# The first four blocks of u as slabs, with other buffers, orders and engines around them

### What does this kernel compute?

```python
h = rms_norm(x, pre_norm)
u_ssm, g_ssm, xc, bc, cc, g_conv, r_ssm, r_conv = split(h @ w_in)
y = gelu(s5_ssm(u_ssm, ...))          # diagonal complex state space model over all earlier positions
y = y * sigmoid(y @ w_glu + b_glu) * silu(g_ssm)
z = bc * causal_dwconv(cc * xc, conv_w) * silu(g_conv)
merged = sigmoid(r_ssm) * (y @ w_ssm_out) + sigmoid(r_conv) * (z @ w_conv_out)
x = x + rms_norm(merged @ w_o, post_norm)
x = x + rms_norm((p @ w_ple) * sigmoid(x @ w_ple_gate), ple_norm)
```

### What was edited?

Blocks 0 to 3 of x come as four slabs (`xs`), each with two of the eight k for all four blocks, and alternate with the four units of weights `wu`; for each k TensorE does the hi by hi products of the four blocks, then the lo by hi, then the hi by lo. The first half slab comes in one DMA with the small columns (gain, taps, state parameters), and the first half of the weights comes from ScalarE's queue. The fill matmuls before the first product go from 16 to 22. The rows of x, whose squares ScalarE sums, get six buffers instead of two. The gain on h (hx) moves from VectorE to ScalarE, in eight pieces. V is combined for the first eight pairs of groups once their four V are out, and then for the second eight. TensorE does six g_conv units instead of five ahead of the powers, the scan outputs are placed later in its queue, and VectorE's and ScalarE's pieces are put in another order, in the tables and around the convolution.

```diff
-    units = [("x", 0), ("wu", 0), ("x", 1)] + [("wu", i) for i in range(1, KD // 2)]
-    units += [("x", b) for b in range(2, NPRIOR + 1)]
+    units = [(name, i) for i in range(KD // 2) for name in ("xs", "wu")]
+    units += [("x", b) for b in range(SLAB_BLOCKS, NPRIOR + 1)]
...
-    SQ_RING = 2
-    WARM_UP, IN_WAIT = 16, 3
+    SQ_RING = 6
+    WARM_UP, IN_WAIT = 22, 3
...
-    PIECES = [(("x", 0), 0), (("wu", 0), 0), (("wu", 0), 1), (("x", 1), 0), (("wu", 1), 0), (("wu", 1), 1),
-              (("x", 0), 1), (("x", 1), 1), (("wu", 2), 0), (("wu", 2), 1), (("wu", 3), 0), (("wu", 3), 1)]
-    PIECES += [(u, None) for u in UNITS if u[0] == "x" and u not in HALVED]
+    last_unit.update({("u", b): used_index["xs", KD // 2 - 1] for b in range(SLAB_BLOCKS)})
+    PIECES = [((name, i), j) for i in range(KD // 2) for j in range(2) for name in ("xs", "wu")]
+    PIECES += [(u, None) for u in UNITS if u[0] == "x"]
...
-        cols_in = at("cols_in", 122.875, [P, COLUMNS])
+        first_tile = at("first_tile", 204.5, [P, HALF + COLUMNS])
+        cols_in = first_tile[:, HALF:HALF + COLUMNS]
...
-        rows_x = [at(f"rows_x{i}", 196.5 + 4 * i, [P, D]) for i in range(SQ_RING)]
+        rows_x = [at(f"rows_x{i}", (196.5, 200.5, 160, 164, 168, 172)[i], [P, D]) for i in range(SQ_RING)]
...
+            sp.dma_start(first_tile[:], first_in).then_inc(columns_loaded, 16)
             for u in UNITS:
-                if u == ("x", 6):
-                    sp.dma_start(hx[:], x_ext).then_inc(ext_loaded, 16)
                 if u == ("gc", 0):
+
+                    wait_lo(sp, ("xs", 0))
...
-                src = x_blocks[u[1]] if u[0] == "x" else w_units[weight_index[u]]
-                sp.dma_start(slot(u)[:], src).then_inc(raw_full[n % RAW], 16)
-                if u[0] == "x" and u[1] >= 3:
-                    for b in {3: (0, 1), 4: (2,), 5: (3,), 6: (4,), 7: (5, 6, 7)}[u[1]]:
-                        rows_in(b)
+                if u[0] == "x":
+                    src = x_blocks[u[1] - SLAB_BLOCKS]
+                else:
+                    src = x_slabs[u[1]] if u[0] == "xs" else w_units[weight_index[u]]
+                cols = half_cols(1) if n < 2 else slice(0, D)
+                sp.dma_start(slot(u)[:, cols], src[:, cols]).then_inc(raw_full[n % RAW], 16)
+                for b in {("wu", 3): (0, 1), ("x", 5): (2, 3), ("x", 7): (4, 5, 6, 7)}.get(u, ()):
+                    rows_in(b)
+                if u == ("x", 6):
+                    sp.dma_start(hx[:], x_ext).then_inc(ext_loaded, 16)
...
-            act.dma_start(cols_in[:], columns).then_inc(columns_loaded, 16)
+            act.dma_start(slot(("wu", 0))[:, half_cols(0)],
+                          w_units[weight_index["wu", 0]][:, half_cols(0)]).then_inc(first_wu, 16)
...
+            def gained_hidden():
+
+                act.wait_ge(ext_loaded, 16)
+                act.wait_ge(columns_loaded, 16)
+                for k in range(KD):
+                    last = S.activation(hx[:, k, :], hx[:, k, :], ACT.Copy, scale=gain_d[:, k:k + 1])
+                last.then_inc(hx_gained, 1)
...
-            hi_x(3)
+            hi_upto((("wu", KD // 2 - 1), 1))
+            hi_x(4)
             square(0)
             square(1)
-            hi_x(4)
+            hi_x(5)
             square(2)
-            hi_x(5)
             square(3)
             hi_x(6)
+            gained_hidden()
             square(4)
             u_out(0)
             u_out(1)
...
             xc_copy(0)
             xc_copy(1)
+            conv_hi(0)
             hi_tail("co", 0, 0)
-            conv_hi(0)
+            conv_hi(1)
+            hi_tail("co", 0, 1)
             xc_copy(2)
             hi_tail("co", 0, 2)
-            conv_hi(1)
             xc_copy(3)
+            hi_tail("co", 0, 3)
+            conv_hi(2)
             hi_tail("so", 0, 0)
-            conv_hi(2)
+            conv_hi(3)
             hi_tail("so", 0, 1)
-            conv_hi(3)
             act.wait_ge(columns_loaded, 16)
...
-                dve.wait_ge(ext_loaded, 16)
-                yield V.tensor_tensor(hx[:], hx[:], gain_d.unsqueeze(2).to_broadcast([P, KD, TX]), ALU.mult)
+                dve.wait_ge(hx_gained, 1)
...
-            run(step_size(), splits(2))
+            run(step_size(), splits(("wu", KD // 2 - 1)))
             run(magnitude(), itertools.islice(turn_steps, 16))
-            lo_x(3)
+            lo_x(4)
             run(turn_steps, block_norms(0))
             dve.wait_ge(ident_ready, 2)
             run(own_diagonal(), itertools.islice(mag_steps, 5), itertools.islice(table_steps, 13))
-            lo_x(4)
+            lo_x(5)
             run(itertools.islice(table_steps, 4), mag_steps)
-            lo_x(5)
+            lo_x(6)
+            run(itertools.islice(table_steps, 2))
             run(own_hidden())
-            run(itertools.islice(table_steps, 2))
-            lo_x(6)
-            run(itertools.islice(table_steps, 6))
             lo_x(7)
-            run(itertools.islice(table_steps, 2))
-            run(table_steps, block_norms(1))
+            run(itertools.islice(table_steps, 4))
+            run(itertools.islice(table_steps, 4), block_norms(1))
+            run(table_steps)
             powers()
             run(input_factor(), block_steps())
...
+            def combine(step_r, step_i, low, high, pairs):
 
                 n = len(range(*low.indices(NPRIOR)))
-                shape = [P, PAIRS, n, GC]
-                x0, x1_, x2, x3 = (w[:, 0:PAIRS * n * GC].rearrange("p (a n h) -> p a n h", n=n, h=GC) for w in tree)
-                by_r, by_i = (w.unsqueeze(2).unsqueeze(3).to_broadcast(shape) for w in (step_r, step_i))
-                far_r, far_i = (v_all[:, ri, :, high, :] for ri in range(2))
-                near_r, near_i = (v_all[:, ri, :, low, :] for ri in range(2))
+                m = PAIRS // 2
+                shape = [P, m, n, GC]
+                x0, x1_, x2, x3 = (w[:, 0:m * n * GC].rearrange("p (a n h) -> p a n h", n=n, h=GC) for w in tree)
+                by_r, by_i = (w[:, pairs].unsqueeze(2).unsqueeze(3).to_broadcast(shape) for w in (step_r, step_i))
+                far_r, far_i = (v_all[:, ri, pairs, high, :] for ri in range(2))
+                near_r, near_i = (v_all[:, ri, pairs, low, :] for ri in range(2))
...
-            dve.wait_ge(v_ready, G // 4)
-            for _ in combine(t("a1r"), t("a1i"), slice(0, 6, 2), slice(1, 6, 2)):
-                pass
-            for _ in combine(t("a2r"), t("a2i"), slice(0, 7, 4), slice(2, 7, 4)):
-                pass
-            for _ in combine(t("a4r"), t("a4i"), slice(0, 1), slice(4, 5)):
-                pass
+            for half in range(2):
+                pairs = slice(PAIRS // 2 * half, PAIRS // 2 * (half + 1))
+                dve.wait_ge(v_ready, G // 8 * (half + 1))
+                for _ in combine(t("a1r"), t("a1i"), slice(0, 6, 2), slice(1, 6, 2), pairs):
+                    pass
+                for _ in combine(t("a2r"), t("a2i"), slice(0, 7, 4), slice(2, 7, 4), pairs):
+                    pass
+                for _ in combine(t("a4r"), t("a4i"), slice(0, 1), slice(4, 5), pairs):
+                    pass
             dve.wait_ge(b_raw_loaded, 16)
...
             conv(0)
-            lo_tail("co", 0, 0)
             conv(1)
             conv_lo(0)
+            lo_tail("co", 0, 0)
+            conv_lo(1)
+            lo_tail("co", 0, 1)
+            conv(2)
             lo_tail("co", 0, 2)
-            conv(2)
-            conv_lo(1)
+            conv_lo(2)
+            lo_tail("co", 0, 3)
+            conv(3)
             lo_tail("so", 0, 0)
-            conv(3)
-            conv_lo(2)
+            conv_lo(3)
             lo_tail("so", 0, 1)
-            conv_lo(3)
             dve.wait_ge(glu_sig, 1)
...
-            def u_first(blocks):
-
+            def u_slabs():
+
+                blocks = range(SLAB_BLOCKS)
                 o = [opened(("u", b)) for b in blocks]
                 for k in range(KD):
-                    ks = slice(k * P, (k + 1) * P)
+                    x_piece, w_piece = (("xs", k // 2), k % 2), (("wu", k // 2), k % 2)
+                    x_hi, x_lo = (w[:, piece_cols(x_piece)].rearrange("p (b t) -> p b t", t=NT)
+                                  for w in hi_lo(x_piece[0]))
+                    pe.wait_ge(hi_done, piece_count[w_piece])
                     for b in blocks:
-                        if k % 4 == 0:
-                            pe.wait_ge(lo_done, piece_count[("x", b), k // 4])
-                        pe.wait_ge(lo_done, piece_count[("wu", k // 2), k % 2])
-                        x_hi, x_lo = hi_lo(("x", b))
-                        last = three(o[b], x_hi[:, ks], x_lo[:, ks], wu_hi[:, k, :], wu_lo[:, k, :], k == 0, k == KD - 1)
-                        if k == KD - 1:
-                            last.then_inc(unit_used, 1)
+                        M.matmul(o[b], x_hi[:, b, :], wu_hi[:, k, :], start=(k == 0), stop=False)
```

(90 more changed lines are left out.)

### What does the profiler show before the change?

The page is one execution under the profiler, slowest core; times in us unless marked ns, Lnnn a source line. Parts: engine busy times, 40 slices in busy tenths (PEclk is TensorE's granted clock), DMA queues, the critical chain, the costliest instruction groups (busy, mean ns, idle before and its releaser), DMA issues.

```text
span 228.9 us, 3742 instructions; the slowest of 8 cores (224.2 to 228.9 us)
## 1 busy us (share of the span) xinstructions
PE 210.7 (92%) x1422; PEld 175.8 (77%) x1422; DVE 187.3 (82%) x446; ACT 85.7 (37%) x134; POOL 1.8 (1%) x8
## 2 busy tenths in 40 slices
PE   8399999999999799999899999999999899996970
PEld 8378888888999699543446999999997688775860
DVE  0497989999994199999999999510999999999955
ACT  2485645620398310211010100102645943995240
POOL 1000000010000000000000000000000000000000
PEclk9859999999999999999999999999999999999996
DMA  6997897399999968989678989899999999950002
GB/s 139 293 281 288 220 277 256 124 308 312 324 316 329 365 216 260 279 255 295 224 230 284 273 273 282 265 261 345 365 324 329 346 340 337 320 203 11 1 0 92
DMA packets 16578, 58.63 MB, mean 256 GB/s; under 512 B 1968, under 2 KB 2096, under 8 KB 16560
## 3 DMA queue, kind: packets, MB, share of 16 engines
q1 hardware_dynamic: 16416, 58.34, 80.3%
q10 hardware_dynamic: 144, 0.05, 0.2%
HBM read 57.86 MB, written 0.52 MB: 255 GB/s over the span
## 4 chain that ended last, share of the span: by engine, by line
PE 58%; DVE 22%; DMA 8%; ACT 5%; issue 4%; SPq 1%; DVEq 0%; ACTq 0%
PE banks L1238 13%; PE banks L1210 11%; PE banks L1212 10%; PE banks L1211 10%; DMA raw<-in_w_units 8%; PE banks L1250 5%; DVE tree L655 4%; ACT ring_hi L460 4%; DVE ring_lo L655 3%; PE banks L1319 3%; DVE rot L655 2%; PE banks L1303 2%; DVE cv L661 1%; DVE rot L987 1%; PE banks L1294 1%
## 5 line engine op out<-in xcount | busy, mean ns | idle before, releaser
L1238 PEld LDWEIGHTS banks<-hx,raw 128*128 128x128 f32 x576 | 65.0, 191 | 1.1 <-issue 0.9
L1238 PE MATMUL banks<-hx,raw 128*128 128x128 f32 (+1 forms) x576 | 65.7, 275 | 0.0
L655 DVE TENSOR_TENSOR ring_lo<-raw,ring_hi 128x1024 fp32r<-128x1024 f32 (+1 forms) x40 | 45.3, 1166 | 12.2 <-ACT ring_hi L460 11.8
L460 ACT ACTIVATE ring_hi<-raw 128x1024 fp32r<-128x1024 f32 (+1 forms) x40 | 38.4, 1008 | 21.0 <-DMA raw<-in_x_blocks 11.8
L1210 PE MATMUL banks<-wu_hi,ring_hi 128*128 128x512 f32 x64 | 26.3, 411 | 3.5 <-DVE wu_lo L661 3.5
L1250 PE MATMUL banks<-raw,hx 128*128 128x512 f32 x64 | 28.3, 597 | 0.0
L1212 PE MATMUL banks<-wu_hi,ring_lo 128*128 128x512 f32 x64 | 25.9, 404 | 0.0
L1211 PE MATMUL banks<-wu_lo,ring_hi 128*128 128x512 f32 x64 | 25.9, 404 | 0.0
L1250 PEld LDWEIGHTS banks<-raw,hx 128*128 128x128 f32 x64 | 11.9, 190 | 14.3 <-issue 14.1
L1210 PEld LDWEIGHTS banks<-wu_hi,ring_hi 128*128 128x128 f32 x64 | 12.6, 197 | 6.9 <-issue 3.7
L1212 PEld LDWEIGHTS banks<-wu_hi,ring_lo 128*128 128x128 f32 x64 | 12.6, 197 | 2.7
(11 more groups left out here) (177 smaller groups left out, 325.1 us busy)
## 6 DMA issues: line engine op xcount, KB each, us to landing
raw<-in_w_units SPq DMA_DIRECT2D x88, 512.0 KB, 9.9
raw<-in_x_blocks SPq DMA_DIRECT2D x8, 512.0 KB, 10.0
rows_x<-in_x_rows SPq DMA_DIRECT2D x8, 512.0 KB, 7.4
hx<-in_x_ext SPq DMA_DIRECT2D x1, 520.0 KB, 8.4
b_c<-in_b_blk SPq DMA_DIRECT2D x1, 512.0 KB, 12.7
post_row<-in_post_norm SPq DMA_DIRECT2D x1, 512.0 KB, 9.8
ple_row<-in_ple_norm SPq DMA_DIRECT2D x1, 512.0 KB, 10.4
x_own<-in_x_nat SPq DMA_DIRECT2D x1, 512.0 KB, 11.6
```

Of the source, the lines that this page charges most:

```text
L460: S.activation(hi[:, cols], slot(u)[:, cols], ACT.Copy).then_inc(hi_done, 1)
L655: return V.tensor_tensor(o, a, b, op)
L1238: last = M.matmul(o[:, cols], w[:, at_k:at_k + P], moving(k), start=(k == 0), stop=(k == k_count - 1))
```

### How long did it take before?

| what | value |
|---|---|
| time, median of 3 runs | 230.49 us (230.39 to 230.61) |
| profiled execution: its own time, span of the slowest core | 230.72 us, 228.9 us |
| spans of the 8 cores | 224.2 to 228.9 us |
| mean granted TensorE clock of the slowest core | 0.975 |
| TensorE matmuls busy (1,422) | 210.7 us, 92% |
| VectorE busy | 187.3 us, 82% |
| ScalarE busy | 85.7 us, 37% |
| 16 DMA engines, main queue, share of the span | 80.3%, 58.34 MB |
| chain that ended last, by engine | PE 58%, DVE 22%, DMA 8%, ACT 5%, issue 4% |

### Faster or slower?

The kernel after takes 222.31 us (median of 4 runs, 221.87 to 223.29) and the kernel before, beside it, 230.44 us (230.22 to 230.61).

What follows compares the result with a forecast made beforehand. The prediction took TensorE to bound the kernel where the change acts; 4.6 + 1.1 + 0.3 - 0.5 gave 5.5 us saved, or 225.0 us, with a range of 222.8 to 228.6 us.

Steps and rivals of the forecast that it cites:

- Four blocks end 4.6 us earlier: Start of TensorE's products of u: first product at 9.2 us, four blocks ending near 31.0 us, 4.6 us saved.
- clock theory: Start: six more fills shrink the gap to under 1 us, so the clock stays up; later put at 3.1 us.
- Supply holds, 1.8 us of DMA for 2.7 us of TensorE: First blocks: one k takes 2.7 us on TensorE but about 1.8 us of DMA, so data keeps up.
- Up to 0.5 us of new waiting for the powers: At the powers: TensorE asks at about 64.1 us, before VectorE has them ready, costing up to 0.5 us.
- The 1.1 us at the scan inputs goes: Scan inputs: the 1.1 us wait goes, as V combined in halves starts earlier and TensorE asks later.
- 0.3 us around the convolution: Around the convolution: a new order of pieces may give 0.3 us more.

### Why the start was forecast well and the rest too small

The main cause of the measured 8.1 us is the start: on the slowest cores 4.8 of 8.5 us of span are won before the powers, and in the mean of the eight cores 3.9 of 6.5 us (both with the g_conv unit that moved ahead of the powers counted in). The first product comes at 8.9 us instead of 10.7 us, and 96 products run at a granted clock of 1.00 in 21.9 us instead of 24.5 us, in part at 0.50. What stands behind that is the supply. With only the fill lengthened, 16 to 22 matmuls, the kernel before won 1.0 us and nothing of it at the start. With the fill put back to 16 the kernel after, the slab kernel, lost nothing: 221.3 us. From there it lost 3.2 us with whole first pieces (the first slab and the first unit of weights in one DMA of 512 KB each), and 3.3 us with two row buffers instead of six. These losses are not shares that add up, and the share of the order by slabs alone was not measured.

Step by step:

- **Four blocks end 4.6 us earlier.** Right in size: their products end 4.5 us earlier, and the fifth block starts 4.9 us earlier, as a small norm product no longer stands ahead of it. Wrong in what held it: I put the first product at 9.2 us by its data, and the first weights were ready at 7.3 us; the fill, which ends near 8.9 us, was the limit. (The first piece of weights is half of a unit of 512 KB, not a quarter; the 0.57 MB counted it as half.) The clock theory behind it, that a longer fill buys the upper clock, was wrong as a cause. With the longer fill alone the clock still fell in three of eight cores, which were busy 1.1, 1.7 and 2.2 of the 4 us from 9 to 13 us, while a core that was busy 1.9 of them kept it. In the slab kernel it held with 16 fill matmuls too: there TensorE waited at most 0.85 us for its first product and hardly after it. The Trainium skill, "TensorE: Matmul & The Clock Gate", section "What's actually happening", says that the throttled state is the default and that activity releases it; by that rule, what keeps the clock is work that goes on. The windows up to 20 us agree one way: each fall in them stands behind a wait of TensorE. The other way they don't, as with whole first pieces two cores waited 2.9 and 3.1 us and kept 1.00.
- **Supply holds, 1.8 us of DMA for 2.7 us of TensorE.** It held, but I priced bytes only and left out the issuing queue: before, SyncE stood from 8.5 to 23.3 us at the third rows of x, waiting for a square. The slowest core's TensorE paid nothing for it at the old pace. At the new pace two row buffers cost 3.3 us, so the six buffers of the change are part of why supply held.
- **Up to 0.5 us of new waiting for the powers.** Missed: no core waits. I took 1.24 us off the slowest core's VectorE chain and left the rest of it in place. But that chain was late from its start: it began when the columns came, at 8.02 us, and the other seven at 4.9 to 7.0 us. After, all begin by 6.7 us. The powers are ready 1.5 us earlier in the mean of the eight cores (62.9 us instead of 64.4 us), hardly more than the 1.24 us, but 4.1 us earlier from slowest core to slowest core (61.73 us instead of 65.79 us). TensorE asks at 63.1 to 64.2 us. On six cores the powers are ready only 0.3 to 0.4 us before it does, so it came close: with V combined in one piece, the outputs at their old places and only five g_conv units ahead of the powers, the cores waited 0.2 to 1.4 us for them.
- **The 1.1 us at the scan inputs goes.** Right: it measured 1.0 us, and came back as 1.1 us with that same old middle, which cost 1.7 us in all by the medians. Which of the three removes it was not parted.
- **0.3 us around the convolution.** The stretch became 1.2 us shorter, but not by the new order: with the old order put back the kernel took 222.0 us and had no wait there. Before, the slowest core had a wait of 0.8 us for y_lo (the remainder part of y), another 0.5 us, and the other six none. What removed it was not isolated; the earlier work of all engines ahead of it is the candidate.
- **Left out: the hole in the products of V.** TensorE stood still in front of the last two of the 128 records there. This is the step that failed most: the sum has no term for it, which puts it at nothing, and it gave 1.8 us on the slowest core. The list of waits before showed it as 1.4 us with "issue" as its releaser. It left all eight cores when six fill matmuls were added to the kernel before and nothing else, and that kernel gained about the 1.0 us that the holes had taken in the mean. Why there was a hole, and why it left, is open. Had it stayed, the gain would have been about 6.3 us, an estimate from 8.1 less 1.8, or 224.1 us, inside the range.
- **Summed:** 5.5 forecast, 0.2 more at the start, 0.5 for the wait that didn't come, 1.8 for the hole, 0.9 for the convolution, less 0.1 at the scan inputs and 0.4 in the last stage, make 8.4 of the 8.5 us of span.

Beside the terms there is the metric: the slowest core counts. Before, first products began anywhere from 8.4 to 10.7 us on the eight cores, with the clock near 0.50 for a few microseconds in seven of them, and the spans ran from 224.2 to 228.9 us. After, they ran from 219.5 to 220.4 us. The mean span fell by 6.5 us, from 226.5 to 220.0 us, and the slowest by 8.5 us. The spread was there when the products of V began (67.7 to 71.4 us before, 66.7 to 67.7 us after), so it comes from the start, and with most of it gone the slowest core wins more than the mean.

### What carries over to other kernels?

Before lengthening a clock fill, ask whether the data behind it could come earlier and keep TensorE going: here smaller first pieces, six row buffers and an order that gets 24 products out of the first 1 MB instead of 12 out of the first 1.5 MB did the work together, and the longer fill did none. When an engine is made faster, look in the queue that issues its DMAs for waits that were harmless at the old pace. Price every idle row of the list of waits, also one whose releaser is unknown, and look at the rows of all cores when the slowest one sets the time: a chain that is late on one core only is not late in the kernel, and a slack of 2.2 us on one core can be 0.3 us on six others.

### What did the hardware show that I had not expected?

- A hole of 0.4 to 1.8 us in TensorE's stream, on all eight cores in front of the last two records of the products of V, with no releaser in the profile, and gone on all eight with six more matmuls 60 us earlier. The Trainium skill, "Runtime: NRT & Kernel Launch", section "Instruction fetch mechanics", says that engines stream their instructions in blocks of 256 and that crossing into the next one is mostly hidden. Whether the hole is such a crossing that was not hidden no run here shows.
- The first 256 KB of weights and 300 KB of x and columns, on two queues, were both used by 6.62 us in the kernel after, where the first 1 MB of before reached ScalarE at 9.09 us. The Trainium skill, "DMA: Bandwidth & Descriptors", section "Issuing engines are not separate DMA queues", says that DMAs of both queues run on the same 16 engines and interleave. These times fit it, as fewer bytes stood ahead of the first piece, but they don't test it, as the queue was changed with the size.
- A gap of the same length can cost the clock or not. With the whole first pieces and 16 fill matmuls, core 3 worked 6.1 us on the fill, waited 2.05 us for its first product, and the granted clock was 0.52 in the window from 9 to 11 us. Cores 2 and 4 of the same execution worked 5.3 and 5.4 us, waited longer, 2.85 and 3.05 us, and stayed at 1.00. With only the fill lengthened to 22 in the kernel before, core 0 waited 2.05 us and stayed at 1.00. So neither the gap nor the fill ahead of it tells by itself, and what decides is open. The granted clock has to be read from the windows of each core.
